# Seven block products in place of eight in 32 of the 44 up-stage chunks of a decoder layer

## The diff under test

In each up stage, chunks 0 to 3, 20 and 21 stay as they were. Chunks 4 to 19 are computed by a scheme of the Strassen kind: the input features (1024) are two halves, the outputs of a chunk are gate and up, the tokens two halves of 272, so a chunk is eight block products of 128 outputs by 512 features by 272 tokens; seven products of sums of blocks stand for them. Four sums of x are made once in a stage (VectorE), with their high parts (ScalarE) and rests (VectorE), during the first chunks. The sums of weights are made for every chunk by VectorE, two of them in banks 4 and 5; ScalarE makes the seven high parts, GpSimd the rests of operands 0, 2, 4 and 6, VectorE those of 1, 3 and 5, in four regions in rotation. The products go to banks 0 to 3, each as twelve matmuls in one bank, three of them on top of an earlier product; VectorE adds them up to the four blocks, and the gated values stand in banks 6 and 7. Both weight units of such a chunk are released together, with the rest of operand 6. Some tables and semaphores move to make room, and the load of `p_raw` waits for the end of the seven-product chunks. The diff, cut to its core (blank lines left out; the `wait_` helpers wait for the semaphore of the step that they name):

```diff
+        VS = sb("first_plus_sixth", [128, 2, HALF], at=y_at + 4 * T * 4)
+        QW = sb("w_operands", [128, 4, UNIT_TILES, 128], F32R, at=split_at)
...
+        E2, E3 = (BANK[4 + n][:, :].rearrange("p (a n) -> p a n", a=4) for n in range(2))
+        GATED = [BANK[6 + n][:, 0:HALF] for n in range(2)]
         REV_COPIES = 64
...
+        SEVEN_FROM, SEVEN_TO = 4, 20
+        SEVEN_N0 = (1, 2 + SEVEN_TO - SEVEN_FROM)
+        SEVEN_LOOPS = (SEVEN_TO - SEVEN_FROM) // 4 - 1
+        REGIONS = (0, 2, 1, 3)
...
+        def w_operand(w, i, d, o):
+            gate, up = raw_of(w, i, d, 0)[0], raw_of(w, i, d, 1)[0]
+            return (RAW[:, gate, 0:4, :], E2[:], RAW[:, up, 0:4, :], E3[:], RAW[:, gate, 4:8, :], E2[:],
+                    RAW[:, up, 4:8, :])[o]
+        def op_parts(w, i, d, o):
+            g = region(w, i, d, o)
+            return QW[:, g, 0:4, :], QW[:, g, 4:8, :]
...
+            def op_rest(w, i, d, o):
+                wait_high(pool, w, i, d, o)
+                if o == 6:
+                    wait_sum(pool, w, i, d, 4)
+                high, low = op_parts(w, i, d, o)
+                out = nc.gpsimd.tensor_tensor(low, w_operand(w, i, d, o), high.bitcast(F32), ALU.subtract)
+                if o == 6:
+                    out.then_inc(S["lo_ready"], 2)
+                else:
+                    out.then_inc(S["op_rest"], 1)
+            def seven(w, i, d):
+                op_rest(w, i, d, 4)
+                op_rest(w, i, d, 6)
+                if not is_last(w, i, d):
+                    op_rest(w, i, d + 1, 0)
+                    op_rest(w, i, d + 1, 2)
+            def up_rests(w):
+                name = ("wi1", "wi2")[w]
+                for u in range(4 * w, 2 * SEVEN_FROM):
+                    rest(name, u // 4, u % 4)
+                op_rest(w, 0, 0, 0)
+                op_rest(w, 0, 0, 2)
+                with pool.Fori(0, SEVEN_LOOPS) as i:
+                    for d in range(4):
+                        seven(w, i, d)
+                for d in range(4):
+                    seven(w, SEVEN_LOOPS, d)
+                wait_product(pool, w, SEVEN_LOOPS, 3, 4)
+                for j in range(4):
+                    rest(name, UP_ITERS - 1, j)
...
+                def op_high(i, d, o):
+                    if o in (0, 4):
+                        act.wait_ge(raw_loaded[raw_of(which, i, d, 0)[0]], raw_of(which, i, d, 0)[1])
+                    elif o == 6:
+                        act.wait_ge(raw_loaded[raw_of(which, i, d, 1)[0]], raw_of(which, i, d, 1)[1])
+                    else:
+                        wait_sum(act, which, i, d, 4 if o == 5 else 3)
+                    out = nc.scalar.activation(op_parts(which, i, d, o)[0], w_operand(which, i, d, o), ACT.Copy)
+                    if o == 6:
+                        out.then_inc(S["hi_ready"], 2)
+                    else:
+                        out.then_inc(S["op_high"], 1)
+                def seven(i, d):
+                    c, s, last = chunk_at(which, i, d), d % 2, is_last(which, i, d)
+                    wait_product(act, which, i, d, 0)
+                    nc.scalar.activation(VS[:, s, :], BANK[0][:, 0:HALF], ACT.Copy).then_inc(S["first_sb"], 1)
+                    op_high(i, d, 4)
+                    wait_product(act, which, i, d, 1)
+                    op_high(i, d, 5)
+                    wait_product(act, which, i, d, 2)
+                    op_high(i, d, 6)
+                    wait_product(act, which, i, d, 3)
+                    if not last:
+                        op_high(i, d + 1, 0)
+                    else:
+                        high(u0, UP_ITERS - 1, 0, 8, free=(which, i, d, 3))
+                    wait_product(act, which, i, d, 4)
+                    if not last:
+                        op_high(i, d + 1, 1)
+                    act.wait_ge(S["hl_done"], c + KF * which)
+                    nc.scalar.activation(GATED[0], BANK[0][:, 0:HALF], ACT.Silu).then_inc(S["first_sb"], 1)
+                    if not last:
+                        wait_product(act, which, i, d, 5)
+                        op_high(i, d + 1, 2)
+                    wait_part(act, which, i, d, "c12")
+                    nc.scalar.activation(GATED[1], GATED[1], ACT.Silu).then_inc(S["silu_done"], 1)
+                    if not last:
+                        wait_product(act, which, i, d, 6)
+                        op_high(i, d + 1, 3)
+                    else:
+                        high(u0, UP_ITERS - 1, 1, 8)
+                    act.wait_ge(S["h_done"], c + (KF * which + 1))
+                    for n, (a, b) in enumerate(HALVES):
+                        out = nc.scalar.activation(HH[:, bass.ds(c, 1), a:b].rearrange("p a n -> p (a n)"), GATED[n],
+                                                   ACT.Copy)
+                    out.then_inc(S["hh_done"], 1)
...
+                act.wait_ge(S["unit_used"], u0 + 7)
+                silu(1, 1)
+                op_high(0, 0, 0)
+                op_high(0, 0, 1)
+                act.wait_ge(S["unit_used"], u0 + 8)
+                op_high(0, 0, 2)
+                op_high(0, 0, 3)
+                with act.Fori(0, SEVEN_LOOPS) as i:
+                    for d in range(4):
+                        seven(i, d)
+                if which == 0:
+                    act.wait_ge(S["rev_out"], 16)
+                for d in range(4):
+                    seven(SEVEN_LOOPS, d)
                 pair(UP_ITERS - 1, lambda i, j: high_of(u0 + 4 * i + j))
 
...
+            def token_sums(which):
+                parts = [[Y[:, 4 * k:4 * k + 4, a:b] for a, b in HALVES] for k in range(2)]
+                (b11, b12), (b21, b22) = parts
+                t1, t2, t3, t4 = TS
+                def pairs(t):
+                    return t.rearrange("p (a b) n -> p a b n", b=2)
+                v.tensor_tensor(t1, b12, b11, ALU.subtract).then_inc(S["t_part"], 1)
+                v.tensor_tensor(t3, b22, b12, ALU.subtract).then_inc(S["t_part"], 1)
+                dve.wait_ge(S["t_part"], 8 * which + 1)
+                v.tensor_tensor(t2, b22, t1, ALU.subtract).then_inc(S["t_part"], 1)
+                dve.wait_ge(S["t_part"], 8 * which + 3)
+                v.tensor_tensor(t4, pairs(b21), pairs(t2), ALU.subtract).then_inc(S["t_part"], 1)
...
+                def weight_sum_three(i, d):
+                    gate, at = raw_of(which, i, d, 0)
+                    dve.wait_ge(raw_loaded[gate], at)
+                    up, at = raw_of(which, i, d, 1)
+                    dve.wait_ge(raw_loaded[up], at)
+                    v.tensor_tensor(E3, RAW[:, gate, 0:4, :], RAW[:, up, 0:4, :], ALU.subtract
+                                    ).then_inc(S["sum_ready"], 1)
+                def weight_sums_two_one(i, d):
+                    gate, up = raw_of(which, i, d, 0)[0], raw_of(which, i, d, 1)[0]
+                    wait_sum(dve, which, i, d, 1)
+                    v.tensor_tensor(E2, RAW[:, up, 4:8, :], E3, ALU.subtract).then_inc(S["sum_ready"], 1)
+                    wait_sum(dve, which, i, d, 2)
+                    v.tensor_tensor(RAW[:, up, 0:4, :], E2, RAW[:, gate, 0:4, :], ALU.add
+                                    ).then_inc(S["sum_ready"], 1)
+                def op_rest(i, d, o):
+                    wait_high(dve, which, i, d, o)
+                    high, low = op_parts(which, i, d, o)
+                    v.tensor_tensor(low, w_operand(which, i, d, o), high.bitcast(F32), ALU.subtract
+                                    ).then_inc(S["op_rest_d"], 1)
+                def hidden_rest(i, d):
+                    c = chunk_at(which, i, d)
+                    dve.wait_ge(S["hh_done"], c + (KF * which + 1))
+                    for n, (a, b) in enumerate(HALVES):
+                        def part(t):
+                            return t[:, bass.ds(c, 1), a:b].rearrange("p a n -> p (a n)")
+                        last = v.tensor_tensor(part(HL), GATED[n], part(HH).bitcast(F32), ALU.subtract)
+                    last.then_inc(S["hl_done"], 1)
+                def seven(i, d):
+                    c, s, last = chunk_at(which, i, d), d % 2, is_last(which, i, d)
+                    vs, lo, hi = VS[:, s, :], half(HF, s, 0), half(HF, s, 1)
+                    op_rest(i, d, 3)
+                    wait_rest(dve, which, i, d, 1)
+                    v.tensor_tensor(E2, RAW[:, raw_of(which, i, d, 0)[0], 4:8, :], E2, ALU.subtract
+                                    ).then_inc(S["sum_ready"], 1)
+                    if d > 0:
+                        hidden_rest(i, d - 1)
+                    wait_first(dve, which, i, d, 1)
+                    wait_product(dve, which, i, d, 1)
+                    v.tensor_tensor(vs, vs, BANK[1][:, 0:HALF], ALU.add).then_inc(S["part_done"], 1)
+                    op_rest(i, d, 5)
+                    wait_product(dve, which, i, d, 2)
+                    wait_part(dve, which, i, d, "v")
```

(206 more changed lines are left out.)

67 lines of the change are left out of this document (55 added, 12 removed).

## The program it belongs to

```python
D_MODEL, D_FF = 1024, 2816

def swiglu(x, wi, wo):
    gate, up = jnp.split(x @ wi, 2, axis=-1)      # x: 544 x 1024, wi: 1024 x 5632
    return (jax.nn.silu(gate) * up) @ wo

# per layer
x = layer_norm(ALPHA * x + 0.5 * swiglu(x, wi1, wo1), g0, b0)
...
h = layer_norm(ALPHA * h + 0.5 * swiglu(h, wi2, wo2), g2, b2)
```

## Baseline

| | before |
|---|---|
| median of 3 runs | 1452.98 us (1452.03 to 1454.9) |
| profiled execution, its own time | 1451.17 us |
| span of its profile | 1449.5 us |
| PE busy | 1366.3 us (94%) |
| DVE busy | 543.5 us (37%) |
| ACT busy | 455.1 us (31%) |
| POOL busy | 638.0 us (44%) |
| matmuls | 12059 |

### Its profile

How to read it: one execution, slowest core, us unless ns; L and a number is a source line. 1 busy time by engine, 2 the same in 40 slices (tenths; PEclk the granted TensorE clock), 3 DMA queues, 4 the chain that set the end, 5 groups by cost and what they waited for, 6 DMA issues and landing times.

```text
span 1449.5 us, 30740 instructions
## 1 busy us (share of the span) xinstructions
PE 1366.3 (94%) x12059; PEld 1263.4 (87%) x12059; DVE 543.5 (37%) x1340; ACT 455.1 (31%) x841; POOL 638.0 (44%) x455
## 2 busy tenths in 40 slices
PE   7999999999989999999885796989999999999988
PEld 7899999999979879975663565979999999999888
DVE  3222222200252246788899323272222222200454
ACT  3222222211262343257653421162222222211541
POOL 3344444455465645222465504644433334453642
PEclk9999999999999999999997998999999999999999
DMA  6399665766355533432396897444656567665121
GB/s 248 112 264 321 241 204 197 265 230 206 119 182 177 158 84 103 138 113 59 100 334 207 280 320 275 149 135 149 213 189 215 187 220 256 221 223 172 59 74 44
DMA packets 88960, 269.84 MB, mean 186 GB/s; under 512 B 28210, under 2 KB 28595, under 8 KB 88601
## 3 DMA queue, kind: packets, MB, share of 16 engines
q1 hardware_dynamic: 81160, 253.24, 51.9%
q0 software_dynamic: 6656, 12.60, 3.2%
q10 hardware_dynamic: 1040, 2.62, 1.2%
HBM read 259.78 MB, written 109.10 MB: 254 GB/s over the span
## 4 chain that ended last, share of the span: by engine, by line
PE 82%; DVE 9%; POOL 3%; issue 2%; ACT 2%; DMA 2%; ACTq 0%; SPq 0%; DVEq 0%; POOLq 0%
PE bank L1614 22%; PE bank L1618 22%; PE bank L1616 22%; DVE idx_scores L1456 2%; DVE idx_scores_left L1402 2%; POOL w_rest L579 2%; DVE topk_lists L1401 2%; PE bank L1662 2%; PE bank L2158 1%; PE bank L1664 1%; PE bank L1663 1%; DMA cache_a_ring<-in_cache_a 1%; PE bank L1974 1%; PE bank L1986 1%; PE bank L1964 1%
## 5 line engine op out<-in xcount | busy, mean ns | idle before, releaser
L579 POOL TENSOR_TENSOR w_rest<-w_raw,w_high 128x1024 fp32r<-128x1024 f32 (+2 forms) x159 | 410.2, 2580 | 602.6 <-ACT w_high L747 601.6
L747 ACT ACTIVATE w_high<-w_raw 128x1024 fp32r<-128x1024 f32 (+2 forms) x159 | 180.1, 1133 | 767.6 <-PE bank L1618 733.5
L1614 PE MATMUL bank<-x_high,w_high 128*128 128x272 f32 x1808 | 377.5, 290 | 8.7 <-DVE x_rest L1024 8.7
L1618 PE MATMUL bank<-x_high,w_rest 128*128 128x272 f32 x1808 | 375.1, 289 | 0.0
L1616 PE MATMUL bank<-x_rest,w_high 128*128 128x272 f32 x1808 | 373.8, 288 | 0.0
L1614 PEld LDWEIGHTS bank<-x_high,w_high 128*128 128x128 f32 x1808 | 284.9, 189 | 15.5 <-POOL w_rest L579 8.6
L1616 PEld LDWEIGHTS bank<-x_rest,w_high 128*128 128x128 f32 x1808 | 285.1, 189 | 0.0
L1618 PEld LDWEIGHTS bank<-x_high,w_rest 128*128 128x128 f32 x1808 | 283.3, 190 | 0.0
L1056 DVE SCALAR_TENSOR_TENSOR hidden<-silu_gate,bank 128x272 f32<-128x272 f32 x88 | 34.6, 434 | 386.8 <-ACT silu_gate L767 386.8
L1614 PE MATMUL bank<-hidden_high,w_high 128*128 128x272 f32 x616 | 127.7, 288 | 0.0
L1618 PE MATMUL bank<-hidden_high,w_rest 128*128 128x272 f32 x616 | 127.5, 288 | 0.0
(11 more groups left out here) (317 smaller groups left out, 1829.5 us busy)
## 6 DMA issues: line engine op xcount, KB each, us to landing
out_a_sample<-in_cache_a SPq DMA_DIRECT2D x73, 1344.0 KB
w_raw<-in_w_wi SPq DMA_DIRECT2D x88, 512.0 KB, 5.1
cache_a_ring<-in_cache_a SPq DMA_DIRECT2D x112, 384.0 KB, 5.8
w_raw<-in_w_wo SPq DMA_DIRECT2D x32, 704.0 KB, 5.6
w_raw<-in_w_w_in SPq DMA_DIRECT2D x26, 512.0 KB, 3.7
kv_b_pages<-in_cache_b POOLq DMA_DIRECT2D x96, 64.0 KB, 4.9
w_raw<-in_w_gate SPq DMA_DIRECT2D x8, 640.0 KB, 3.9
bias_toeplitz<-rev_bias POOLq DMA_DIRECT2D x32, 128.0 KB, 2.6
```

What stands on the lines that cost most here:

```text
L579: nc.gpsimd.tensor_tensor(rest_part(u0, i, j)[:, 0:tiles, :], RAW[:, slot, 0:tiles, :], high_part(u0, i, j)[:, 0:tiles, :].bitcast(F32), A ...
L747: nc.scalar.activation(high_part(u0, i, j)[:, 0:tiles, :], RAW[:, slot, 0:tiles, :], ACT.Copy).then_inc(S["hi_ready"], 1)
L1614: mm(banks[n][:, 0:HALF], wh, xh[n], start=start, stop=False)
L1618: last = mm(banks[n][:, 0:HALF], wl, xh[n], start=False, stop=stop)
```

## Measured

New time over old: 0.9921, so faster.

The changed kernel takes 1440.51 us (median of 6 runs, 1437.5 to 1445.98) against 1452.57 us (6 runs, 1450.26 to 1454.9) before: ratio 0.9921, 95% interval 0.99 to 0.9941. It is faster by 12 us; the forecast was 1415 us with a range from 1403 to 1438.

What follows compares the result with a forecast made beforehand. The prediction took TensorE alone to bound the up stages: 1453 us, less 48 for 384 dropped matmuls, plus 11 of losses (waits 5, joints 2, DMA stalls 4), gave 1416; it predicted 1415 us, range 1403 to 1438.

Steps and rivals of the forecast that it cites:

- TensorE bounds the up stages, and the change takes 384 matmuls off that path, 47.9 us: Up stages: TensorE alone limits; 84 matmuls a chunk for 96, 10.47 us for 11.97, over 32 chunks: -47.9 us.
- VectorE has 8.7 us of work in 10.47 us and keeps up with about 1 us to spare: Seven-product chunks: seven operations of 512 elements and nine of 272, 8.7 us, each step ending before TensorE wants it.
- Twelve matmuls into one bank cost nothing: Products: runs of three matmuls into one bank go at 398 in 50 us, so twelve should cost nothing.
- Two more waits at each product's start, 5 us: Seven-product chunks: two more semaphore waits at each of 224 product starts, estimated at 0.02 us, 5 us lost.
- 4 us of DMA stalls: Weight loads: both units freed at once, landing 11.8 us against about 11 us from release to need; 4 us lost.
- the 0.91 share of the first stage: First up stage: DMA queues already at a 0.91 share before the change, named in support of 4 us of stalls.
- The joints of the stages, 2 us: Up stages: the two joints of each stage, counted as a loss of 2 us.
- the token sums: Start of each up stage: the sums fall in the four ordinary chunks ahead, with no loss entered for them.
- The rival of the forecast: Up stages: handoffs and GpSimd raise VectorE to 12.1 us a chunk, setting the time near 1457 us; slower given 0.05.

Runs made afterwards that it cites:

- after: The kernel as changed, with seven products in chunks 4 to 19 of each up stage, against the kernel before: 1440.51 us, ratio 0.9921.

## Review

### Why the prediction was wrong

The sign was right and the size was not: 12 us came where 38 were forecast, outside the range.

**The main cause of the measured outcome: the second weight unit of a chunk landed too late, behind a cache copy.** Seven products in place of eight take 384 matmuls off, at 0.1247 us each 47.9 us. In the kernel as changed, both weight slots of a chunk are released together and loads and 1344 KB copies alternate on one queue, so in the case read from the trace the second load lands 10.2 us after its issue while the first needs 3.7. VectorE forms the first sum of weights for the next chunk in the middle of a chunk, waits there for the load (51.7 us in two stretches of 160 us), and with it the block sums that TensorE waits for. With the 42 copies of the up stages left out the kernel took 1414.35 us; with all copies, but both loads issued ahead of them, 1414.8 us; with the slot of a chunk's first unit alone released earlier, 1419.54 us; the kernel as changed 1440.51. The kernel before, without those copies, stayed at 1453.68 us. This is 26 of the 36 us that were lost; most of the rest went at the starts of the stages.

The Trainium skill, in "DMA: Bandwidth & Descriptors", section "Queues, rings and completion order", says that each DMA engine takes the descriptors of a ring in order. The 10.2 us of the load behind a copy beside the 3.7 us of the one ahead of it agree with that.

Point by point:

- *TensorE bounds the up stages, and the change takes 384 matmuls off that path, 47.9 us.* Right: 12059 matmuls went to 11675, and with both loads ahead of the copies a chunk takes 10.53 us at the mean against 10.47 forecast, the first chunk of each stage apart.
- *VectorE has 8.7 us of work in 10.47 us and keeps up with about 1 us to spare.* Right once the loads are in time: with loads first, VectorE is busy for 121 of 160 us (7.97 us a chunk of 10.53) and TensorE for 159.4. In the kernel as changed it does not hold, as VectorE itself waits for the loads.
- *Twelve matmuls into one bank cost nothing.* Right, or nearly: 1272 matmuls start in 160 us with loads first, 1280 in the same stretch before, and the 8 missing hold the waits of the next point too.
- *Two more waits at each product's start, 5 us.* Too high. A chunk takes 0.06 us more than its 84 matmuls would, about 2 us for 32 chunks.
- *4 us of DMA stalls, since landing takes 11.8 us and a load is needed 11 us after its release.* This is the step that failed: the term measured 26 us. The forecast counted the time from release to need as 11 us, and it is 8.8 (GpSimd's rest ends at 1094.0, VectorE is at the sum at 1102.8). In the kernel before it was about 20.5 us, an estimate: units came every 6.0 us through four slots, 24 us for a round, less some 3.5 us from the start of a unit's high part to the end of its rest, which freed the slot. The landing of 11.8 us was a median of 60 to 170 us of the kernel before, which begins with the store of the bias table, told in the next point; in the second up stage of that kernel it was 4.9 us. What the loads met after the change was neither: with both slots released together, a load stood 1.2 us behind a copy in place of 5.3 us, and took 10.2 us. Nor do 11.8 us of landing against 11 us of time give 4 us of stalls; that size was set without a working. The forecast named only the 0.91 share of the first stage. The stalls came in the second as well, at a share of 0.63 (21.7 us of VectorE's time in 160 us), and all but went away there at 0.74 with the loads first (1.2 us): order and time of release make them, not the share.
- *The joints of the stages, 2 us.* Too low. In every kernel with seven products the first such chunk of the first stage is long: 16.1 us in the kernel as changed, 16.8 us with loads first. The load that holds it up was issued at 60.1 us with loads first (58.5 us in the kernel as changed), into a stretch in which the store of the bias table (2560 KB, ScalarE's queue) keeps the DMA engines at a share of 0.9 and more, and landed 19.6 us later in either. With loads first TensorE then stood for 3.5 us and ran at half its clock for some 5 us, which makes 6.3 us over a steady chunk. In the kernel before, loads beside the same store took as long (18.8 us at the median of 60 to 90 us), and with 20 us to spare TensorE never stopped. Another 0.9 us is the first chunk of the second stage (11.40 us), and 1.3 us the very start, where TensorE waits for a rest of GpSimd (1.6 us in the kernel as changed). While VectorE makes the four sums of x, two of GpSimd's passes over a unit take 9.2 us together, in place of 4.8 before. This part is not the same in every execution: with the slot of the first unit released earlier they took 6.4 us, and TensorE did not wait. The forecast had put the token sums at nothing.

The sum of what stays with both loads ahead of the copies: 47.9 - 6.3 - 0.9 - 1.3 - 2 = 37 us, and measured 38. That the bias store delays that one load is read from the trace alone and was not tried.

The rival of the forecast, in which VectorE needs 12.1 us a chunk through handoffs and waits beside GpSimd and so sets the time, is refuted by the same 10.53 us. One part of it exists: the third sum of weights takes 1.6 us in place of 0.69 where GpSimd is at work, and the spare time of VectorE takes it up.

### What to carry to other kernels

A change that takes work off the engine that sets the time also draws the deadlines of its buffers together: write down, for each ring, when a slot is released and when its next content is needed, before and after; here that went from about 20.5 to 8.8 us, and it decided the outcome. Where loads with a deadline share a queue with copies that have none, issue the loads that were released together first; here the same bytes then cost nothing. A wait that the profile puts down to VectorE or ScalarE has to be followed back to the DMA: TensorE's own list of waits showed 4.4 us in 100 us and no load at all.

### What the runs showed of the hardware

- A weight load of 512 KB landed in 3.5 to 4.8 us on quiet queues, in 10.2 us when issued 1.2 us behind one copy of 1344 KB on its queue, in 5.7 us when issued 5.3 us behind it, and in 19.6 us while a 2560 KB store ran on another queue, though only about 0.5 MB went over the loads' own queue in those 22 us. The DMA queues of after, 58 to 80 us (packets, MB, share of 16 engines):

```profile
q10 hardware_dynamic: 869, 2.22, 88.8%
q1 hardware_dynamic: 144, 0.52, 6.0%
```

- A stop of some 3 us of TensorE was paid twice here. The windows of after without copies around the stop:

```profile
74.00:76.00 2.00, 2.00 (x17) 1.78 (x15) 0.00 (x0) 0.00 (x0) 1.18 (x1) 1.00 0.99 236
76.00:78.00 2.00, 0.01 (x1) 0.00 (x0) 0.00 (x0) 0.00 (x0) 0.00 (x0) 1.00 1.00 171
78.00:80.00 2.00, 0.49 (x2) 0.49 (x3) 1.59 (x3) 0.00 (x0) 0.00 (x0) 0.70 0.94 102
80.00:82.00 2.00, 2.00 (x11) 2.00 (x11) 1.30 (x3) 1.19 (x3) 0.00 (x0) 0.50 0.93 102
82.00:84.00 2.00, 2.00 (x11) 2.00 (x11) 1.82 (x6) 1.13 (x3) 1.28 (x1) 0.50 0.97 355
84.00:86.00 2.00, 2.00 (x12) 2.00 (x12) 1.78 (x4) 1.34 (x4) 0.00 (x0) 0.59 0.50 197
86.00:88.00 2.00, 2.00 (x19) 2.00 (x18) 0.68 (x2) 0.87 (x2) 1.30 (x1) 1.00 0.01 2
```

  The granted clock goes from 1.00 to 0.50 (2.4 to 1.2 GHz) after TensorE has been idle, stays there for about 5 us with TensorE busy all the time (about 3 us in the kernel as changed, after a stop as long), and 11 matmuls start in 2 us in place of 17 or 18. The many short stops of the steady chunks in after, up to 1.2 us in the second stage, left the clock at 1.00.

- VectorE's sums with one side in a bank kept 0.69 us whatever GpSimd did. The third sum, with both inputs in SBUF, took 0.69 us alone and 1.6 us when GpSimd had just begun a pass over SBUF. The Trainium skill, in "SBUF — State Buffer", section "Who interferes with whom", says that an instruction of VectorE with two SBUF inputs contends with one of GpSimd that reads SBUF, and calls the ports that they share an exclusive lock; the 1.62 us at 1099.34 us of the run with loads first, beside GpSimd's passes from 1099.10 us on, agree. From its timeline:

```profile
1099.34 1.62 DVE L1337 TENSOR_TENSOR bank<-w_raw 128x512 f32<-128x512 f32 x1
...
1101.22 0.68 DVE L1344 TENSOR_TENSOR bank<-w_raw,bank 128x512 f32<-128x512 f32 x1
...
1099.10 3.01 POOL L753 TENSOR_TENSOR w_operands<-w_raw,w_operands 128x512 fp32r<-128x512 f32 x2 [1.30 <-ACT w_operands L927]
```
